# A seven-product FFN: all operand sums on VectorE, one running PSUM bank, two products per cast

**Trace summary.** The page is one execution under the profiler, slowest core; times in us unless marked ns, Lnnn a source line. Parts: engine busy times, 40 slices in busy tenths (PEclk is TensorE's granted clock), DMA queues, the critical chain, the costliest instruction groups (busy, mean ns, idle before and its releaser), DMA issues.

```text
span 1448.3 us, 25903 instructions
## 1 busy us (share of the span) xinstructions
PE 1302.1 (90%) x10321; PEld 1234.7 (85%) x10321; DVE 1121.4 (77%) x1450; ACT 608.0 (42%) x1052; POOL 525.6 (36%) x350
## 2 busy tenths in 40 slices
PE   5888988899868999999999999997888989898877
PEld 5788988898868999999888898797788888898777
DVE  6989989899888357676766535447899989998986
ACT  5454444444544224326534613224444354444433
POOL 4565566546631000002111000103566566556530
PEclk8999999999999999999999999998999999999988
DMA  4322333243233322324055754612322423333321
GB/s 141 88 58 73 104 87 88 62 114 88 59 84 92 89 74 74 88 74 132 13 132 188 226 182 146 233 30 59 88 81 66 117 59 90 87 90 86 88 59 62
DMA packets 208185, 139.44 MB, mean 96 GB/s; under 512 B 5526, under 2 KB 196224, under 8 KB 208068
## 3 DMA queue, kind: packets, MB, share of 16 engines
q1 hardware_dynamic: 200240, 110.39, 27.3%
q0 software_dynamic: 7664, 27.27, 5.7%
q10 hardware_dynamic: 164, 0.16, 0.0%
HBM read 129.92 MB, written 7.88 MB: 95 GB/s over the span
## 4 chain that ended last, share of the span: by engine, by line
PE 42%; DVE 27%; POOL 12%; issue 11%; ACT 5%; DMA 1%; SPq 1%; another core or an unknown queue 0%; ACTq 0%; DVEq 0%; POOLq 0%
PE ps L2080 39%; DVE ring_lo L1231 10%; POOL w_sum L552 5%; DVE x L1290 3%; POOL w_sum L557 2%; POOL hf L571 2%; POOL hf L569 2%; POOL hf L568 2%; ACT ring_hi L769 2%; DVE hf L1349 2%; ACT hs_hi L808 2%; DVE hs_lo L1357 1%; DVE gt L1343 1%; DVE evac_u L1285 1%; DVE hf L1343 1%
## 5 line engine op out<-in xcount | busy, mean ns | idle before, releaser
L2080 PE MATMUL ps<-xs_hi,ring_hi 128*128 128x272 f32 x1232 | 367.7, 298 | 60.2 <-DVE ring_lo L1231 43.4
L2080 PE MATMUL ps<-xs_lo,ring_hi 128*128 128x272 f32 x1232 | 357.0, 290 | 0.0
L2080 PE MATMUL ps<-xs_hi,ring_lo 128*128 128x272 f32 x1232 | 355.1, 288 | 0.0
L1231 DVE TENSOR_TENSOR ring_lo<-raw_job,ring_hi 128x512 fp32r<-128x512 f32 (+1 forms) x204 | 297.6, 1461 | 13.1 <-ACT ring_hi L769 10.9
L2080 PEld LDWEIGHTS ps<-xs_hi,ring_hi 128*128 128x128 f32 x1232 | 232.3, 189 | 82.3 <-DVE ring_lo L1231 68.6
L769 ACT ACTIVATE ring_hi<-w_sum 128x512 fp32r<-128x512 f32 (+1 forms) x272 | 165.1, 616 | 301.3 <-POOL w_sum L557 162.5
L552 POOL TENSOR_TENSOR w_sum<-raw_job 128x1024 f32<-128x1024 f32 (+1 forms) x68 | 185.8, 2732 | 243.7 <-DVE ring_lo L1231 147.4
L1231 DVE TENSOR_TENSOR ring_lo<-w_sum,ring_hi 128x512 fp32r<-128x512 f32 (+1 forms) x272 | 212.1, 792 | 54.1 <-ACT ring_hi L769 54.0
L2080 PE MATMUL ps<-hs_hi,ring_hi 128*128 128x272 f32 x616 | 185.6, 301 | 58.9 <-DVE x L1299 31.5
L2080 PEld LDWEIGHTS ps<-xs_hi,ring_lo 128*128 128x128 f32 x1232 | 232.9, 189 | 0.0
L2080 PEld LDWEIGHTS ps<-xs_lo,ring_hi 128*128 128x128 f32 x1232 | 232.4, 189 | 0.0
(11 more groups left out here) (395 smaller groups left out, 2199.0 us busy)
## 6 DMA issues: line engine op xcount, KB each, us to landing
raw_job<-in_ffn_w_gate SPq DMA_DIRECT2D x44, 512.0 KB, 5.1
raw_job<-in_ffn_w_up SPq DMA_DIRECT2D x44, 512.0 KB, 5.2
raw_job<-in_ffn_w_down SPq DMA_DIRECT2D x32, 512.0 KB, 5.0
raw<-in_w_in SPq DMA_DIRECT2D x30, 512.0 KB, 3.8
raw_job<-in_ffn_w_down SPq DMA_DIRECT2D x16, 384.0 KB, 3.9
kv<-in_cache_mem_k POOLq DMA_DIRECT2D x6, 1024.0 KB, 6.5
kv<-in_cache_mem_v POOLq DMA_DIRECT2D x6, 1024.0 KB, 8.5
raw<-in_w_out SPq DMA_DIRECT2D x8, 512.0 KB, 3.8
```

Of the source, the lines that this page charges most:

```text
L1231: dve.tensor_tensor(ring_lo[i % 4][:, 0:hs], weight(J, p_), ring_hi[i % 4][:, 0:hs].bitcast(F32), ALU.subtract).then_inc(sem("prod_lo"), 1)
L2080: return pe.matmul(out, lhsT, rhs, start=start, stop=stop, skip_group_check=onto)
```

**Starting point.**

| what | value |
|---|---|
| median of 3 runs | 1450.86 us (1449.77 to 1452.04) |
| profiled execution | 1450.13 us, span 1448.3 us |
| TensorE busy (matmul) | 1302.1 us, 90% |
| VectorE busy | 1121.4 us, 77% |
| ScalarE busy | 608.0 us, 42% |
| GpSimd busy | 525.6 us, 36% |
| chain that ended last | TensorE 42%, VectorE 27%, GpSimd 12%, issue 11%, ScalarE 5% |

**Reference program.**

```python
def _swiglu(x, wg, wu, wd):
    return (jax.nn.silu(x @ wg) * (x @ wu)) @ wd
...
    x = x + 0.5 * _swiglu(_rmsnorm(x, w['ffn1_norm_g']), w['ffn1_w_gate'], w['ffn1_w_up'], w['ffn1_w_down'])
...
    x = x + 0.5 * _swiglu(_rmsnorm(x, w['ffn2_norm_g']), w['ffn2_w_gate'], w['ffn2_w_up'], w['ffn2_w_down'])
```

**Modification.**

- GpSimd does nothing in the FFNs. The scheme is another form of seven products with sums made in place: each job's four weight blocks (and one copy of a block) are loaded into five half-size slots; VectorE makes two sums in one instruction (`add_left`, 128x1024), and one more after the split of P1 and one after that of P2 (`split_lo`, 128x512 each). VectorE also makes all the sums of h (`h_sums`) and of the normed x (`xf_sums`).
- Products are cast in pairs where both blocks have one size: one ScalarE and one VectorE instruction for two ring slots. The ring has five slots; a job of four tiles has three pairs and a single one.
- P1, P6, P7 and P4 of a job accumulate one after the other into one PSUM bank. After each of P1, P6 and P7 ScalarE copies the bank out (`part_of`); the next of them may start only when the copy is done. One other product runs between two of these four. Final combinations add the copies, on VectorE.
- The order of products, their banks, the semaphores and the job sizes (chunks of 4, 4 and 3 instead of 3, 4 and 4) follow from that. The stages between the FFNs are as before.

```diff
-        ORDER = (P1, P6, P7, P5, P2, P4, P3)
-        CHUNKS = ((0, 3), (6, 4), (14, 4))
+        ENTRY = (P1, P2, P5, P6, P7, P4, P3)
+        SLOT = {P1: 0, P6: 0, P3: 1, P2: 1, P4: 2, P7: 3, P5: 4}
+        CHUNKS = ((0, 4), (8, 4), (16, 3))
...
+                if J == N_JOB * n + 2:
+                    SEQ += [(J, P1)]
+                elif JOBS[J][0] == "down" and JOBS[J - 1][0] == "up":
+                    SEQ += [(J - 1, P3), (J, P1)]
+                else:
+                    SEQ += [(J, P1), (J - 1, P3)]
+                pairs += [(k,)] if J == N_JOB * n + 2 else [(k, k + 1)]
+                k = len(SEQ)
+                SEQ += [(J, P6), (J, P5), (J, P7), (J, P2), (J, P4)]
+                pairs += [(k, k + 1), (k + 2, k + 3), (k + 4,)]
...
-            def sum_weights(J):
...
-                pool.tensor_tensor(W[:, 0:2, 0:hs], r4[:, 2:3, :].broadcast_to([128, 2, hs]), r4[:, 0::3, :],
-                                   ALU.subtract).then_inc(sem("sum_made"), 1)
...
-                pool.tensor_tensor(W[:, 2, 0:hs], W[:, 1, 0:hs], r4[:, 0, :], ALU.subtract)\
-                    .then_inc(sem("sum_made"), 1)
...
-                pool.tensor_tensor(W[:, 3, 0:hs], r4[:, 1, :], W[:, 2, 0:hs], ALU.add)\
-                    .then_inc(sem("sum_made"), 1)
...
+            def split_hi(g):
...
+                if last_ % N_PROD >= 5:
+                    act.wait_ge(sem("prod_mm"), last_ - 4)
+                elif last_ >= N_PROD:
+                    act.wait_ge(pe_unit, N_UNIT - (1 if last_ - N_PROD < 2 else 0))
+                act.activation(ring_part(g, 0), sources(g), ACT.Copy).then_inc(sem("prod_hi"), 1)
...
-                if p_ == P1:
+                if p_ in (P1, P6, P7):
                     act.wait_ge(sem("prod_mm"), k + 1)
...
+                    act.activation(part_of(J, p_), ps[:, x_bank(J), 0:HT], ACT.Copy, scale=-1.0 if p_ == P7 else 1.0)\
+                       .then_inc(sem("part_made"), 1)
...
-                dve.tensor_tensor(ring_lo[i % 4][:, 0:hs], weight(J, p_), ring_hi[i % 4][:, 0:hs].bitcast(F32),
-                                  ALU.subtract).then_inc(sem("prod_lo"), 1)
...
+            def split_lo(g):
+
+                dve.wait_ge(sem("prod_hi"), g + 1)
+                dve.tensor_tensor(ring_part(g, 1), sources(g), ring_part(g, 0).bitcast(F32), ALU.subtract)\
+                   .then_inc(sem("prod_lo"), 1)
+                for k in GROUPS[g]:
+                    J, p_ = SEQ[k]
+                    b_, hs = 5 * (J % 2), half_size(J)
+                    if p_ == P1:
+                        dve.wait_ge(sem("prod_lo"), g + 1)
+                        dve.wait_ge(sem("s13_made"), J + 1)
+                        dve.tensor_tensor(slots[:, b_, 0:hs], slots[:, b_, 0:hs], slots[:, b_ + 4, 0:hs], ALU.add)\
+                           .then_inc(sem("slot_sums"), 1)
+                    if p_ == P2:
...
+                        dve.tensor_tensor(slots[:, b_ + 1, 0:hs], slots[:, b_ + 1, 0:hs], slots[:, b_, 0:hs], ALU.add)\
+                           .then_inc(sem("slot_sums"), 1)
+
+            def add_left(J):
...
+                dve.tensor_tensor(slots[:, b_ + 3:b_ + 5, 0:hs], slots[:, b_ + 3:b_ + 5, 0:hs],
+                                  slots[:, b_:b_ + 3:2, 0:hs], ALU.add).then_inc(sem("s13_made"), 1)
...
-                    xt = x_pair(JOBS[J][3])[:, 1:4, :]
-                    link(dve.scalar_tensor_tensor(out=xt, in0=u[:, :].unsqueeze(1).broadcast_to([128, 3, HT]), scalar=0.5,
-                                                  in1=xt, op0=ALU.mult, op1=ALU.add))
...
+            def evac_left(J):
+
+                dve.wait_ge(sem("part_made"), CHAIN_NO[J, P6] + 1)
+                xt = x_pair(JOBS[J][3])[:, 0:2, :]
+                link(dve.scalar_tensor_tensor(out=xt, in0=parts[:, J % 2, :, :], scalar=0.5, in1=xt,
+                                              op0=ALU.mult, op1=ALU.add))
...
+            def h_sums(J):
...
+                dve.tensor_tensor(hf8[:, 4:6, :], hf8[:, 1:3, :],
+                                  hf8[:, 0, :].unsqueeze(1).broadcast_to([128, 2, HT]), ALU.subtract).then_inc(sem("h_made"), 1)
...
+                negative_sum(hf8, 6, 1, 5).then_inc(sem("h_made"), 1)
...
+                negative_sum(hf8, 7, 6, 3).then_inc(sem("h_made"), 1)
...
-                if p_ == P2:
-                    pe.wait_ge(sem("a_copied"), J + 1)
...
+                if p_ == P6:
+                    pe.wait_ge(sem("part_made"), CHAIN_NO[J, P1] + 1)
+                if p_ == P7:
+                    pe.wait_ge(sem("part_made"), CHAIN_NO[J, P6] + 1)
                 if p_ == P4:
-                    pe.wait_ge(sem("d_read"), J + 1)
+                    pe.wait_ge(sem("part_made"), CHAIN_NO[J, P7] + 1)
```

More of the change, by code:

```diff
@@ L81, in build @@
         xn_lo, _ = at("xn_lo", [128, ND, T], p, F32R)
[L83 to L88, removed]
+        AT_SLOTS = AT_W - 4 * 4 * HALF
+        AT_RING = AT_SLOTS + 10 * 4 * HALF
+        slots, p = at("slots", [128, 10, HALF], AT_SLOTS)
+        ring_w, p = at("ring_w", [128, 5, 2, HALF], AT_RING, F32R)
+        assert p == AT_W + 8 * UNIT * 4
+        raw = [at(f"raw{n}", [128, UNIT], o_)[0] for n, o_ in
+               enumerate((AT_SLOTS + 8 * 4 * HALF, AT_SLOTS + 4 * 4 * HALF, AT_SLOTS + 6 * 4 * HALF, AT_RING))]
+        w_hi, w_lo = [], []
+        p = AT_RING + 8 * HALF
         for n in range(2):
-            t_, p = at(f"w_hi{n}", [128, UNIT], AT_RING + (1 - n) * 8 * UNIT, F32R)
+            t_, p = at(f"w_hi{n}", [128, UNIT], p, F32R)
             w_hi.append(t_)
@@ L152, in build @@
         xf, p = at("xf", [128, 8, 4, HT], p)
-        assert p <= AT_W - 4 * HALF * 4 - 512
-        w_sum.append(at("w_sum1", [128, 4, HALF], AT_HS)[0])
+        assert p <= AT_SLOTS
         hf8, p = at("hf8", [128, 8, HT], AT_SQ - T * 4)
         gt, p = at("gt", [128, 4, HT], p)
[L158 to L164, removed]
+        assert p <= AT_SQ + 6 * T * 4
+        parts, p = at("parts", [128, 2, 2, HT], AT_PARTS)
+        part3, p = at("part3", [128, HT], p)
         z, p = at("z", [128, NZ, T], AT_H)
@@ L365, in build @@
         N_JOB = len(JOBS) // 2
-        SEQ = []
+        SEQ, GROUPS = [], []
         for n in range(2):
-            for p_ in FIRST:
+            base_ = len(SEQ)
+            for p_ in ENTRY:
                 SEQ += [(N_JOB * n, p_), (N_JOB * n + 1, p_)]
+            pairs = [(k, k + 1) for k in range(base_, base_ + 14, 2)]
             for J in range(N_JOB * n + 2, N_JOB * (n + 1)):
-                SEQ += [(J, p_) for p_ in ORDER]
+                k = len(SEQ)
[6 more added lines that the diff above has]
+                pairs += [(k,)] if J == N_JOB * n + 2 else [(k, k + 1)]
+                k = len(SEQ)
+                SEQ += [(J, P6), (J, P5), (J, P7), (J, P2), (J, P4)]
+                pairs += [(k, k + 1), (k + 2, k + 3), (k + 4,)]
+            pairs += [(len(SEQ),)]
+            SEQ += [(N_JOB * (n + 1) - 1, P3)]
+            GROUPS += pairs
@@ L372, in build @@
         N_PROD = len(SEQ) // 2
         AT = {jp: i for i, jp in enumerate(SEQ)}
-        assert N_JOB % 2 == 0
+        assert N_JOB % 2 == 0 and N_PROD == 7 * N_JOB
+        RING_AT = (3, 0)
+        CHAIN = [k for k in range(len(SEQ)) if SEQ[k][1] in (P1, P6, P7)]
+        CHAIN_NO = {SEQ[k]: q for q, k in enumerate(CHAIN)}
         def half_size(J):
             return 128 * (CHUNKS[JOBS[J][2]][1] if JOBS[J][0] == "down" else 4)
+        GROUPS = [g for pair_ in GROUPS for g in
+                  ([pair_] if len({half_size(SEQ[k][0]) for k in pair_}) == 1 else [(k,) for k in pair_])]
@@ L380, in quad_of, with below @@
+        GROUP_OF = {k: g for g in range(len(GROUPS)) for k in GROUPS[g]}
+        G_FIRST = [GROUP_OF[N_PROD * n] for n in range(2)] + [len(GROUPS)]
         def quad_of(J):
             return NF // 2 * JOBS[J][1] + CHUNKS[JOBS[J][2]][0] // 2 + JOBS[J][3]
+        SUM_NO = {}
+        for k in range(len(SEQ)):
+            if SEQ[k][1] in (P1, P2):
+                SUM_NO[SEQ[k][0], P6 if SEQ[k][1] == P1 else P3] = len(SUM_NO) + 1
+        def below(J, p_):
+            return GROUP_OF[AT[J, p_]] + 1
@@ new lines, in ring_slot, with slot_of, two, sources @@
+        def ring_slot(k):
+            return (k % N_PROD + RING_AT[k // N_PROD]) % 5
+        def slot_of(J, p_):
+            return 5 * (J % 2) + SLOT[p_]
+        def two(a_, b_):
+            stop = b_ + 1 if b_ > a_ else b_ - 1
+            return slice(a_, stop if stop >= 0 else None, b_ - a_)
+        def sources(g):
+            q = [slot_of(*SEQ[k]) for k in GROUPS[g]]
+            hs = half_size(SEQ[GROUPS[g][0]][0])
+            if len(q) == 1:
+                return slots[:, q[0], 0:hs]
+            return slots[:, two(q[0], q[1]), 0:hs]
@@ new lines, in ring_part, with x_bank, y_bank, z_bank @@
+        def ring_part(g, part):
+            q = [ring_slot(k) for k in GROUPS[g]]
+            hs = half_size(SEQ[GROUPS[g][0]][0])
+            if len(q) == 1:
```

(211 more changed lines are left out.)

312 lines of the change are left out of this document (109 added, 203 removed).

**Outcome.** New time over old: 0.9328, so faster.

| | before | after |
|---|---|---|
| median of 4 runs | 1450.32 us (1447.35 to 1452.04) | 1352.38 us (1350.91 to 1354.39) |
| ratio after/before, 95% interval | | 0.9328 [0.9308, 0.9348] |
| span of the profiled execution | 1448.3 us | 1351.0 us (this run: 1352.79 us) |
| first FFN, start of its first to start of its last matmul | 431.8 us | 382.3 us |
| between the two FFNs | 540.5 us | 540.6 us |

All of the gain lies in the two FFNs: 861.8 us became 762.3 us, 99.5 us less. The lead-in and the tail grew by about 1 us each.

The account below looks back on a forecast made before the run. VectorE, slowed by GpSimd, was taken to bound the FFNs; with both engines then nearly full, a job falls from 12.15 to about 10.9 us, 1.25 us x 68 = 85 us gained: 1366 us, between 1330 and 1408 us (8 in 10).

Parts of the forecast that it names:

- VectorE sets the pace, and it is slow because GpSimd works beside it: In the FFNs VectorE is busy 181 of 200 us; with GpSimd idle its instructions fall to their undisturbed length.
- The split is slow while it reads the blocks that GpSimd is summing: FFN 128x512 split on VectorE: 0.68 us alone, on average 1.55 us reading blocks GpSimd is summing, 0.82 us otherwise.
- VectorE will need 9.8 us per job, below TensorE's 10.35 us: FFNs: VectorE's need per job falls from 11.0 to an estimated 9.8 us, below TensorE's own pace of 10.35 us.
- 12.15 us per job falls to 10.9 us, 85 us in all: FFN jobs: 12.15 us now, about 10.9 us after; 1.25 us x 68 = 85 us gained, giving 1366 us.
- The running bank may stop TensorE for ScalarE's copies, 1 us three times per job: Rival in the FFNs: exposed copies make a job 13.35 us, the kernel near 1530 us; slower had chance 0.10.
- Pairs save VectorE time but hold ring slots longer: FFN splits: three pairs of at most 1.28 us and one 0.68 us, 4.5 us per job; slots held longer.

**Why the prediction was right, and where its sizes were off.**

The main cause, stated outright: GpSimd's sums held up VectorE's instructions with two SBUF operands, and VectorE set the pace of the FFNs. With all sums moved to VectorE and nothing else changed, the kernel took 1370.63 us against 1451.15 us, 80.5 us of the 98 us gained by the full change; with GpSimd made busy again in the second FFN of the changed kernel, with work that nobody waits for, that FFN went from 380.0 to 452.0 us.

- "VectorE sets the pace, and it is slow because GpSimd works beside it": right. A 128x512 split that took 1.55 or 0.82 us on average takes 0.68 us with GpSimd idle. Of the 194 such splits that issued while a GpSimd sum ran, 190 ended 0.54 to 0.56 us after that sum's end: they had waited for it. The Trainium skill, page "SBUF — State Buffer", section "SBUF: two separate sides", says that the two engines share a port pair as an exclusive lock, taken for a whole instruction by a VectorE instruction with two SBUF inputs against a GpSimd one that reads SBUF. The trace agrees: with GpSimd made busy again, instructions that read PSUM kept their length (0.72 us) while an update from two SBUF operands went from 0.44 to 1.67 us.
- "The split is slow while it reads the blocks that GpSimd is summing": the averages were read rightly, but the data is not the reason. GpSimd made busy on constants, which VectorE does not touch, held the splits up too (1.22 to 1.60 us for a pair). The two averages differ in how often a split meets a sum: 129 of 172 splits of raw blocks issued within one, and 65 of 240 splits of sums.
- Late sums, an explanation that the prediction does not weigh: with no product waiting for a weight sum, but GpSimd as busy as before, the kernel took 1443.25 us, 0.5% less than before. ScalarE's 162 us of waiting for GpSimd were no measure of the loss: once that waiting was gone, VectorE was busy for 99 of every 100 us instead of 91, and its splits grew longer (1.25 us on average against 1.13). The two are not independent, though. With the sums moved to VectorE the FFNs became 75.7 us shorter, and VectorE's busy time in them fell by only 42.1 us (783.8 to 741.6 us); the rest is waiting that ended with the hold-ups, and no run divides it further.
- "VectorE will need 9.8 us per job, below TensorE's 10.35 us": right. Between 200 and 400 us of the changed kernel VectorE was busy for 10.0 us per job, and as much over both FFNs. Two small errors offset each other: splits and weight sums took 6.7 us per job where 7.1 was forecast, the rest 3.3 where the forecast leaves 2.7.
- "12.15 us per job falls to 10.9 us, 85 us in all": the mechanism was right, and the sizes came close partly by luck. In the stretch that the forecast rests on, 200 to 400 us, a job fell to 11.2 us only, a gain of 0.95 us instead of 1.25. Outside it the kernel before had been slower than this stretch shows (12.6 us per job up to 200 us, which became 11.0). Over both FFNs, with their starts and chunk ends, a job took 861.8/68 = 12.67 us before and 762.3/68 = 11.21 us after: 1.46 us less, so 99.5 us. The predicted 1366 us stands against 1352.4 us, within the range of 1330 to 1408 us.
- "The running bank may stop TensorE for ScalarE's copies, 1 us three times per job": it did not. TensorE waited for those copies 18 times, 5.7 us in all. The copies seem rather to have taken waits away: with the sums moved but the old banks kept, TensorE waited 40.8 us for VectorE to read banks; with the change 7.2 us. No run changes the banks alone.
- "Pairs save VectorE time but hold ring slots longer": the second half outweighed the first, as far as one run shows it. With every product cast by itself (and the two-block sum one product earlier) the kernel took 1339.1 us, about 13 us less than with pairs, though VectorE was busy 11.3 us longer.

**What to carry to other kernels.**

Before giving float32 sums to GpSimd to relieve VectorE, compare the lengths of VectorE's two-SBUF-operand instructions with and without a GpSimd instruction beside them: here one job's weight sums cost VectorE about 2.6 us of its own time in the kernel with the sums moved (44.2 us for 17 jobs). GpSimd making weight sums and sums of h had held VectorE up by about 3.4 us per job in the kernel before (230 us over both FFNs; an estimate, the lengths of the held instructions less the length of their kind when nothing ran beside it), and GpSimd doing the like for nobody lengthened VectorE's work by 2.6 us per job (89.5 us for 34 jobs). An engine that is often seen waiting for a slow producer need not gain when that wait ends, if the next engine in the chain is nearly full: here the waits of 162 us were worth 8 us. When two engines are nearly balanced, a finer refill of the ring can be worth more than a saved instruction overhead: here, together with one sum moved, about 13 us.

**What the runs showed of the hardware that was not expected.**

Two casts in one VectorE instruction save less than their lengths say. In the changed kernel's VectorE timeline (L1255 is the split of weights, L1275 a sum of two blocks):

```profile
251.84 0.68 DVE L1255 TENSOR_TENSOR ring_w<-slots,ring_w 128x512 fp32r<-128x512 f32 x1
252.44 1.22 DVE L1275 TENSOR_TENSOR slots<-slots 128x1024 f32<-128x1024 f32 x1
253.58 1.22 DVE L1255 TENSOR_TENSOR ring_w<-slots,ring_w 128x1024 fp32r<-128x1024 f32 x1
```

The second and the third start 0.08 us before the one ahead is listed as ended: a 512-element one costs 0.60 us from start to start, not 0.68, and a 1024-element one 1.14 us, not 1.22. A pair then saves 2 x 0.60 - 1.14 = 0.06 us, not 0.14; for the 202 more instructions of the kernel in which every product is cast by itself (1608 against 1406) that makes an estimated 12.1 us, and its busy time is 11.3 us longer. The prediction had counted with listed lengths.

Work on GpSimd that nobody waits for can cost as much as work on the critical path: 250.8 us of it in the second FFN lengthened that FFN by 72 us. What VectorE pays depends on who comes first: a split that issued within a GpSimd sum ended about 0.55 us after it, while 42 splits during which a GpSimd sum began kept their 0.67 to 0.69 us.
